# The in_b products of a hybrid recurrent decoder step in plain fp32, with no high and low parts

**Profile.** How to read it: one execution, slowest core, us unless ns; L and a number is a source line. 1 busy time by engine, 2 the same in 40 slices (tenths; PEclk the granted TensorE clock), 3 DMA queues, 4 the chain that set the end, 5 groups by cost and what they waited for, 6 DMA issues and landing times.

```text
span 3621.5 us, 61189 instructions
## 1 busy us (share of the span) xinstructions
PE 3384.6 (93%) x24672; PEld 3260.6 (90%) x24672; DVE 1915.4 (53%) x2317; ACT 1253.8 (35%) x1582; POOL 457.1 (13%) x400
## 2 busy tenths in 40 slices
PE   8999996858989999999999799998989999999997
PEld 8998885846989999999999799985989999999997
DVE  5446667485555553355544566914465543455544
ACT  5344443131443332233333435321443332233332
POOL 0027773000000000000000035920000000000000
PEclk9999996979999999999999899976999999999999
DMA  6543331000534454445444544532535444454543
GB/s 202 150 140 109 120 108 44 4 24 16 163 111 151 145 158 150 133 151 151 148 156 137 169 146 122 171 134 116 157 106 155 147 153 151 137 151 145 158 151 109
DMA packets 118661, 474.88 MB, mean 131 GB/s; under 512 B 13424, under 2 KB 15088, under 8 KB 115568
## 3 DMA queue, kind: packets, MB, share of 16 engines
q1 hardware_dynamic: 108864, 421.58, 37.7%
q10 hardware_dynamic: 9648, 51.17, 3.7%
HBM read 450.66 MB, written 22.03 MB: 131 GB/s over the span
## 4 chain that ended last, share of the span: by engine, by line
PE 86%; DVE 8%; ACT 3%; issue 2%; POOL 1%; DMA 1%; ACTq 0%; DVEq 0%; POOLq 0%
PE ps L348 49%; PE ps L352 24%; PE ps L1839 1%; PE ps L1859 1%; ACT w_hi L288 1%; DVE w_lo L296 1%; DVE X L520 1%; PE ps L1413 1%; PE ps L954 1%; DVE M L517 1%; ACT M L501 1%; PE ps L317 1%; PE ps L1362 1%; PE ps L932 1%; PE ps L312 0%
## 5 line engine op out<-in xcount | busy, mean ns | idle before, releaser
L348 PE MATMUL ps<-x_hi,w_hi 128*128 128x320 f32 x4768 | 1428.8, 313 | 44.7 <-DVE x_lo L545 28.7
L288 ACT ACTIVATE w_hi<-raw 128x1024 fp32r<-128x1024 f32 (+1 forms) x756 | 841.6, 1114 | 1746.5 <-PE ps L352 1694.1
L348 PE MATMUL ps<-x_lo,w_hi 128*128 128x320 f32 x4768 | 1419.9, 311 | 0.0
L296 DVE TENSOR_TENSOR w_lo<-raw,w_hi 128x1024 fp32r<-128x1024 f32 (+1 forms) x640 | 834.4, 1306 | 837.2 <-ACT w_hi L288 824.7
L348 PEld LDWEIGHTS ps<-x_hi,w_hi 128*128 128x128 f32 x4768 | 905.7, 190 | 53.4 <-issue 30.7
L348 PEld LDWEIGHTS ps<-x_lo,w_hi 128*128 128x128 f32 x4768 | 905.8, 190 | 0.9
L352 PE MATMUL ps<-x_hi,w_lo 128*128 128x320 f32 x4768 | 800.6, 310 | 10.0 <-POOL w_lo L296 9.8
L352 PEld LDWEIGHTS ps<-x_hi,w_lo 128*128 128x128 f32 x4768 | 726.6, 189 | 13.3 <-POOL w_lo L296 12.7
L296 POOL TENSOR_TENSOR w_lo<-raw,w_hi 128x1024 fp32r<-128x1024 f32 x116 | 301.9, 2609 | 1715.8 <-ACT w_hi L288 1713.9
L348 PE MATMUL ps<-u_hi,w_hi 128*128 128x320 f32 x1408 | 417.7, 311 | 8.3 <-DVE u_lo L607 8.3
L348 PE MATMUL ps<-u_lo,w_hi 128*128 128x320 f32 x1408 | 417.1, 310 | 0.0
(11 more groups left out here) (374 smaller groups left out, 2874.8 us busy)
## 6 DMA issues: line engine op xcount, KB each, us to landing
raw<-in_w_ffn_in SPq DMA_DIRECT2D x352, 512.0 KB, 3.6
raw<-in_w_ffn_out SPq DMA_DIRECT2D x128, 704.0 KB, 4.1
raw<-in_w_in_even SPq DMA_DIRECT2D x116, 512.0 KB, 3.6
raw<-in_w_in_odd SPq DMA_DIRECT2D x96, 512.0 KB, 3.6
raw<-in_w_out_even SPq DMA_DIRECT2D x32, 512.0 KB, 3.6
raw<-in_w_out_odd SPq DMA_DIRECT2D x32, 512.0 KB, 3.6
hS<-in_state_hgrn ACTq DMA_DIRECT2D x4, 1024.0 KB, 5.1
out_hgrn_s<-hS ACTq DMA_DIRECT2D x4, 1024.0 KB, 5.1
```

The source lines that it names most:

```text
L288: nc.scalar.activation(w_hi[s % 2][:, 0:g.kt, :], raw[s % 4][:, 0:g.kt, :], ACT.Copy)\
L296: eng.tensor_tensor(w_lo[s % 2][:, 0:g.kt, :], raw[s % 4][:, 0:g.kt, :], w_hi[s % 2][:, 0:g.kt, :].bitcast(f32), sub).then_inc(sem(f"split ...
L348: nc.tensor.matmul(out, w_hi[s % 2][:, k, :], x[:, kk, :], start=half == 0 and k == 0 and x is xh, stop=False)
```

**Old kernel.**

- time, median of 3 (lowest to highest): 3627.06 us (3624.95 to 3628.56)
- the profiled execution's own time: 3623.46 us
- its span: 3621.5 us
- TensorE matmuls busy: 3384.6 us (93%)
- VectorE busy: 1915.4 us (53%)
- ScalarE busy: 1253.8 us (35%)
- GpSimd busy: 457.1 us (13%)
- GpSimd w_lo, line 296, x116 in all: 301.9 us, 2609 ns each
- chain of waits, share of TensorE: 86%
- mean granted TensorE clock: 0.948

**Computes.**

```python
def even_mixer(h, lb, s_hgrn, s_rwkv, s_shift, p, j):
    z = jnp.einsum('btd,de->bte', h, p['w_in_even'][j])
    z_a, z_b = z[..., :4 * D_A], z[..., 4 * D_A:]      # in_a: 32 tiles of 128; in_b: 26 tiles
    q, f_logit, i, g = split_cols(z_a, [D_A] * 4)
    ...                                                # HGRN2 on z_a, chunked, 8 heads
    prev = jnp.concatenate([s_shift[:, None, :].astype(z_b.dtype), z_b[:, :-1]], axis=1)
    zs = z_b + (prev - z_b) * p['rwkv_mu'][j]          # token shift
    ...                                                # RWKV-7 on zs
    o = jnp.concatenate([o_a, o_b], axis=-1).astype(h.dtype)
    out = jnp.einsum('bte,ed->btd', o, p['w_out_even'][j])
```

**Modification.** in_b has no splitter. TensorE multiplies its raw weights by xw (x times the norm's weights, kept in fp32) in one fp32 product per block; the ring's buffers come free when the unit has been multiplied, GpSimd only scales and shifts the tiles, and ScalarE only empties PSUM. Since xw must live on through the mixer, HGRN's tiles lie in the memory of x_hi and x_lo, and the first RWKV group waits for the HGRN stores before it writes there.

```diff
-        dense("in_b", d["w_in_even"], 26, KU_MODEL, "pool", 32)
+        dense("in_b", d["w_in_even"], 26, KU_MODEL, None, 32)
...
+        def hi_wait(eng, i, s):
+
+            eng.wait_ge(sem("split_hi"), i * 8 + sum(g.splitter is not None for g in owner[:s + 1]))
+
         def ring_load(sp, g):
             def body(i, s):
-                if s >= 4:
+                if s >= 4 and owner[s - 4].splitter is None:
+                    sp.wait_ge(sem("unit_done"), i * 8 + (s - 3))
+                elif s >= 4:
                     split_wait(sp, i, s - 4)
...
-        hK = at("hK", HT0, [P, HG, T])
-        hB = at("hB", HT0 + 2560, [P, HG, T])
+        hK = at("hK", XHL0, [P, HG, T])
+        hB = at("hB", XHL0 + 2560, [P, HG, T])
...
-        hS = at("hS", HT0 + 25728, [P, HG, SEQS, P])
+        hS = at("hS", XHL0 + 30720, [P, HG, SEQS, P])
...
         def fill_act(act):
             g = plan["in_b"]
-            yield 0
-            split_hi(act, 0, g.unit0)
             for u in range(g.units + 1):
                 yield fill_stage(u) + (u == g.units)
-                if u + 1 < g.units:
-                    split_hi(act, 0, g.unit0 + u + 1)
                 if u and u % 2 == 0:
...
             for u in range(g.units):
                 yield fill_stage(u)
-                multiply_unit(pe, 0, g.unit0 + u, x_hi, x_lo)
+                s, half, tile = g.unit0 + u, u % 2, g.tile0 + u // 2
+                raw_wait(pe, 0, s)
+                if half == 0:
+                    pe.wait_ge(sem("tile_out"), tile - 3)
+                for k in range(g.kt):
+                    mm = nc.tensor.matmul(PS[tile % 4][:, 0:T], raw[s % 4][:, k, :], xw[:, half * g.kt + k, :],
+                                          start=half == 0 and k == 0, stop=half == 1 and k == g.kt - 1)
+                mm.then_inc(sem("unit_done"), 1)
...
-            for u in range(g.units):
-                split_lo(pool, "pool", 0, g.unit0 + u)
-                if u >= 6 and u % 2 == 0:
-                    shift_pool(pool, u // 2 - 3)
-            for n in range(g.tiles - 3, g.tiles):
+            for n in range(g.tiles):
                 shift_pool(pool, n)
...
+                if x == G == 0:
+
+                    dve.wait_ge(sem("hgrn_store"), 32 * HGROUPS)
                 for c in range(5):
                     yield at0 + (13 if c < 3 else 15)
                     w("g", 5 * G + c + 1)
```

More of the change, by code:

```diff
@@ L293, in split_lo @@
             raw_wait(eng, i, s)
-            eng.wait_ge(sem("split_hi"), i * 8 + (s + 1))
+            hi_wait(eng, i, s)
             eng.tensor_tensor(w_lo[s % 2][:, 0:g.kt, :], raw[s % 4][:, 0:g.kt, :],
@@ L307, in lead_unit @@
             out = [bank_of(g, t)[:, 0:T] for t in range(4)]
-            pe.wait_ge(sem("split_hi"), s + 1)
+            hi_wait(pe, 0, s)
             pe.wait_ge(sem("x_hi"), 8 * fill + c + 1)
@@ L334, in multiply_unit @@
                 pre_norm_pe(pe, fill)
-            pe.wait_ge(sem("split_hi"), i * 8 + (s + 1))
+            hi_wait(pe, i, s)
             half, tile = n % 2, g.tile0 + n // 2
@@ L645, in build @@
         HG, HGROUPS, HSTAGES = 2, 4, 21
-        hK = at("hK", HT0, [P, HG, T])
-        hB = at("hB", HT0 + 2560, [P, HG, T])
[L648 to L654, removed]
-        hS = at("hS", HT0 + 25728, [P, HG, SEQS, P])
[L656 to L661, removed]
+        hK = at("hK", XHL0, [P, HG, T])
+        hB = at("hB", XHL0 + 2560, [P, HG, T])
+        hEa = at("hEa", XHL0 + 5120, [P, HG, T])
+        hXa = at("hXa", XHL0 + 7680, [P, HG, T])
+        hV = at("hV", XHL0 + 10240, [P, 3, HG, P])
+        hN = at("hN", XHL0 + 13312, [P, 3, HG, P])
+        att0 = at("att0", XHL0 + 16384, [P, HG, 256])
+        att1 = at("att1", XHL0 + 18432, [P, HG, 128])
+        att2 = at("att2", XHL0 + 19456, [P, HG, 64])
+        hS = at("hS", XHL0 + 30720, [P, HG, SEQS, P])
+        hVM = at("hVM", XHL0 + 19968, [P, SEQS, P])
+        hgm_in = at("hgm_in", HT0, [P, 8, 128], i32)
+        hQ = at("hQ", XHL0 + 24064, [P, HG, 64])
+        prompt_S = at("prompt_S", XHL0 + 38912, [P, HG, P])
+        hD = at("hD", XHL0 + 24576, [P, HG, 9])
+        assert XHL0 + 39936 <= Z0 and HT0 + 4096 <= E0 + KT * T * 4
         HSTEPS = {"act": ("sig", "silu", "v", "ln", "le", "n", "osq", "rms", "pse"),
```

**Forecast.** The prediction took TensorE to be close to the limit in the four HGRN groups. Longer units +41 us, recovered idle time -20 and regained clock -14 summed to +7 us, so 3634 us, range 3608 to 3658.

**After the run.** Change in run time: -0.15%.

| | median | lowest to highest | runs |
|---|---|---|---|
| before | 3626.33 us | 3619.53 to 3632.58 us | 20 |
| changed | 3621.44 us | 3616.30 to 3625.53 us | 20 |

The ratio is 0.9985, with a 95% interval of 0.9978 to 0.9992: the kernel is 4.9 us, or 0.15%, faster, where a slower one was forecast as the likeliest case. The profiled execution took 3621.39 us, with a span of 3619.2 us.

A forecast was written before the change was run, and what follows sets the result against it.

The forecast's parts named there:

- the likeliest case: Whole kernel: slower than before, chance 0.43, against 0.28 for within 0.2% and 0.29 for faster.
- The price of a unit: in_b's units on TensorE: 3.53 us in the split form becomes 4.32 us as 8 fp32 products of 0.54 us.
- all 41 us: HGRN groups: TensorE time added by 52 longer in_b units, were every one on the path.
- What the change removes: in_b's splits: some 130 us of GpSimd, 50 us of ScalarE, and the waits on them.
- the waits on them: TensorE's passes idle 6.5 us for ScalarE's high part and 9.8 us for GpSimd's low part, mostly at group starts.
- 20 us of idle time: Four HGRN groups: 20 of TensorE's 33 us idle recovered, by vanished split waits and longer units filling gaps of HGRN's chain.
- half-speed clock: HGRN groups: an estimated 14 us of about 30 us lost to half-speed stretches comes back when the gaps shrink.
- the forecast +7: Whole kernel: the sum +41 - 20 - 14 = +7 us, so 3634 us.
- The way to the other side: Most filler units lie beside VectorE's chain: longer units cost 20 us, waits and throttling return 40; 3607 us; faster: 0.29.
- The move of the tiles: HGRN's tiles: costs nothing, as the new wait on the last HGRN store ends long before its buffer is written.

**Why the prediction was wrong.**

**The main cause.** The change exchanged one limit of the HGRN stage (the four HGRN groups, from 240 us to RWKV's first product) for another that is nearly as long. Before, the stage went mainly at the pace of HGRN's chain on VectorE, which GpSimd's subtractions for the splits blocked; after, it goes at the pace of TensorE's queue with its longer fp32 units. With the splits gone and the units kept at their old length the kernel took 3591.5 us; with GpSimd's and ScalarE's splits done as dead work beside those same units (TensorE neither uses them nor waits for them), 3625.2 us, and with GpSimd's half alone 3631.3 us. So freeing VectorE is worth 34 us. From 3591.5 us the fp32 form, 4.3 us a unit in place of 3.5, brings it back to 3621.4: a cost of 30 us. The difference between the two is the gain of 5 us.

**The price of a unit.** The prediction took 0.54 us for an fp32 product and 4.32 us for a unit, from two existing products. The chain after shows 4.31 to 4.50 us. This step was right. The Trainium skill, "FP8 and Floating Point Precision", section "TensorE Precision Notes", counts four passes of the array for a true fp32 product. Against the three passes of the split form that would be 1.33 times the time, an estimate by that count; by time it was 0.54 us against 3 x 0.147 = 0.44 us here, a ratio of 1.22, and the measurement decides.

**What the units cost on the path.** The prediction charged all 41 us and took back what TensorE would no longer idle. Between the two kernels without splits the cost was 30 us in the total and 26 to 29 in the stage. Some of the added length lies beside HGRN's steps: with short units and no splits TensorE idles 17.8 us of the stage (321.55 less 303.74), with the long ones 9.8. The rest is clock: TensorE's busy time rose by 34 us and not by 41, at a mean granted clock of 0.94 in place of 0.91.

**What the change removes.** This is the step that failed. The prediction named "the waits on them", 6.5 us for the high part and 9.8 us for the low part, and took 20 us of idle time as recovered "by these waits and because longer units fill gaps". Counting the waits missed the larger part. With TensorE freed of all of them, and the splits still done beside units of the old length, the kernel took 3625.2 us against 3624.1 of the kernel before on the same chip: no gain, as TensorE then waited for VectorE instead (23.1 us for HGRN's operands, in place of 9.5). The waits did count once the units were long: there, taking them out made the stage 8.9 us shorter (601.6 to 592.7). What the prediction put at nothing was an engine that it didn't cost at all: VectorE, busy 232.8 us in the stage before and 172.9 after, with the same 342 instructions. With units of the old length, taking away the splits that nobody waited for shortened the stage by 29.5 us (591.1 to 561.6). The trace of the kernel before showed the block: one line of VectorE, one shape, took 0.41 us at 277.47 us and 2.60 at 357.70, the latter beside GpSimd's w_lo. The Trainium skill, "SBUF — State Buffer", section "Who interferes with whom", states that a VectorE instruction with two SBUF inputs contends with a GpSimd instruction that reads SBUF, because its second input comes through the shared read interface. The trace agrees: 2.60 us in place of 0.41, up to the end of GpSimd's instruction, while VectorE's masked copies, with one input in PSUM, kept their mean of 441 ns in both kernels.

**The ledger.** In the forecast's own terms: idle time was to fall by 20 us and fell by 28.9; half-speed clock was to give back 14 us, and TensorE's busy time, which should then have risen by 41 - 14 = 27 us, rose by 21.7 (28.6 and 24.2 in the second trace of the changed kernel). Both terms were short, by 9 and by 5 us, which is the whole way from the forecast +7 to the stage's -7.2. Much of both comes without the unblocked chain. With long units and the splits done beside them as dead work, VectorE was nearly as busy as before (226.2 us), and yet idle time had fallen by 24.1 us (38.7 to 14.6) and busy time risen by only 22.3; the mean granted clock in the stage was 0.95, against 0.89 before and 0.94 after, of 2.4 GHz at full speed and 1.2 at half. Taking the dead splits away as well took only some 5 us more of idle time, as TensorE was by then the limit. In the other order, beside short units, taking them away took 16.6 us of idle time (34.5 to 17.8). The longer units and the freed VectorE win largely the same idle time, and so the miss can't be split between them in one way. Why the clock is lower beside short units stays open. It isn't the idle time alone: with short units and no splits TensorE idled 17.8 us of the stage at 0.91, with long units and the splits waited for 20.4 us at 0.94.

**The way to the other side.** The prediction's rival had the units lie beside VectorE's chain, so that their length would cost little. That comes near the truth as long as the splits are done: with dead splits beside them, longer units moved the stage by 1.7 us (591.1 to 592.7); with splits that TensorE waits for, by 7.1 (594.6 to 601.6). It isn't true once the splits are gone (561.6 to 587.3 or 590.2), and the change does both at once.

**The move of the tiles** was to cost nothing. From RWKV's first product to that of out_even it is 318.8 us before and 319.1 and 318.0 in the two traces after: no cost seen. The move wasn't run by itself, as the split form needs x_hi and x_lo, the memory that HGRN's tiles move into, until in_b is done.

**What stays open.** The totals don't follow the stage to better than some 12 us. From out_even to the end, where no variant differs, the traces show 2708.2 us before, 2712.7 and 2712.9 after, and 2701.2 us in both variants that have in_b's splits back beside long units. Most of the difference lies in the odd layer's mixer, near 2390 to 2530 us, where the half-speed stretches fall differently. Windows of that stretch, of the changed kernel and of the variant with the splits done as dead work beside long units:

```profile
2380.00:2530.00 150.00, 140.01 (x459) 98.12 (x457) 55.90 (x69) 17.60 (x30) 0.00 (x0) 0.60 0.26 106
```

```profile
2383.72:2533.72 150.00, 140.01 (x541) 103.07 (x540) 60.85 (x76) 22.64 (x36) 0.00 (x0) 0.69 0.31 123
```

Both windows start 1473.5 us after out_even's first product. The granted clock is 0.60 in one and 0.69 in the other, and the second gets through 541 passes where the first gets through 459. Whether a kernel favours one placement wasn't settled. The two traces of the changed kernel agree, and with long units and waited-for splits all ten executions lay between 3623.0 and 3626.3 us, though the stage was 7.1 us longer than before, which speaks for it; ten executions of the variant with dead splits and long units span 9 us, which speaks against it. So the measured 4.9 us is in part the stage's 4 to 7 us and in part this.

**What to carry to other kernels.**

Before pricing the removal of an engine's work by who waits for it, compare the durations of one instruction form on its neighbours: the same line and shape at 0.4 and at 2.6 us tells of a block that no wait shows. When a stage has two limits, price a change against both, and judge by the second limit once the first is gone; the run that takes one half of the change alone says more than the sum of idle times. Here the fastest variant points to where the rest lies: without splits, a microsecond of TensorE in the filler units was worth about 0.7 us of the total (30 of 41).

**What the runs showed of the hardware.**

A two-input step of VectorE in SBUF, 0.41 us by itself at 128x256 and 0.49 at 128x320, took 2.57 to 2.64 us beside a 2.4 to 2.5 us subtraction of GpSimd, in the three timelines shown, and GpSimd's scaling of a tile, 0.85 us at its shortest in the trace before, took 2.26 us beside a run of VectorE's steps. So either of the two can be the one held up; the rows don't show what decides it. The same kernel's stage ended 2.9 us apart in two traces, and the program from out_even on, which no variant changes, took 2701 to 2713 us in the traces, with TensorE's half-speed stretches falling differently.
